# Prompt stick-breaking attention: transposes placed in free score columns, the running total added to the scores by a matmul

### Which function is being tuned?

```python
def _stick_breaking(q, k, v, q_pos, k_pos, bias):
    z = jnp.einsum('bqhd,bkhd->bhqk', q, k).astype(jnp.float32) / math.sqrt(HEAD_DIM)
    z = z + bias.astype(jnp.float32)[None, :, None, None]
    mask = (k_pos[None, :] < q_pos[:, None])[None, None]
    log_1m = jnp.where(mask, jax.nn.log_sigmoid(-z), 0.0)
    rest = lax.cumsum(log_1m, axis=3, reverse=True) - log_1m
    a = jnp.where(mask, jnp.exp(jax.nn.log_sigmoid(z) + rest), 0.0)
    return jnp.einsum('bhqk,bkhd->bqhd', a.astype(v.dtype), v)
```

### What was edited?

Four things change in the stage. (1) The running total is no longer turned into a scale factor: ScalarE copies it from PSUM as fp32r (`left`), VectorE forms from it an operand of high and low parts (`carry`), and TensorE adds it to the scores with two more matmuls in each step but a quarter's first (`behind`); ScalarE's weights wait for that. (2) The product with V adds up in PSUM over a quarter and is copied out once (`take_out`), in place of a scaling and an addition per step. (3) Transposes of Q and K, and of finished quarters, no longer take Z buffers of their own: they go into the columns that the narrow diagonal steps leave free. Q and K are loaded by quarters. (4) TensorE's order is now score(k+2), sums(k), weigh(k-1), behind(k), totals(k).

```diff
+def load_prompt_quarter(sp, t, held, p, Q, loaded):
     qk_in = held[:, :].rearrange("p (a n d) -> p a n d", a=2, d=P)
...
+    tiles = slice(Q * TILES // 4, (Q + 1) * TILES // 4)
+    for i, src in enumerate((t["q_sb"], flat(t["k_sb_p"]))):
+        rows = src.rearrange("(n p) c -> p n c", p=P)
+        sp.dma_start(qk_in[:, i, tiles, :], rows[:, tiles, p * P:(p + 1) * P]).then_inc(loaded[Q], 16)
...
+    NALL = NQ * PAIRS
+    EARLY = 2
+    PIECES = 3
...
+    def quarter(g):
+        return NQ * step(g)[0] + step(g)[1]
+    def closing(n):
+        return NP * (n // NQ) + max(i for i, x in enumerate(STEPS) if x[0] == n % NQ)
     def z(g):
...
+        return g % ZS
+    def fills_to(n):
+        return min(n, EARLY) if n <= EARLY else EARLY + PIECES * (n - EARLY)
+    def fill_at(g):
+        p, Q, j, s = step(g)
+        n = quarter(g) + EARLY
+        if s >= PIECES or n >= NALL:
+            return None
+        t0 = QT * (n % NQ)
+        a, b = ((0, 1), (1, 3), (3, 4))[s]
+        return fills_to(n) + s, n // NQ, t0 + a, t0 + b
+    def fill_cols(g):
+        c = first_col(g)
+        p, piece_p, a, b = fill_at(g)
+        return slice(c - (b - a) * P, c)
+    def turn_at(g):
+        n = quarter(g) - EARLY
+        return n if step(g)[3] == 0 and n >= 0 else None
...
-        E = m.sb("E", [P, 3, 512])
-        LE = m.sb("LE", [P, 2, 512])
+        gone_hi = m.sb("gone_hi", [P, 2, 512], F32R)
+        gone = m.sb("gone", [P, 2, 512], F32R)
+        low_row = m.sb("low_row", [P, 1])
...
+        def wait_free(eng, g):
+            if g < ZS:
+                if g > 0:
+                    eng.wait_ge(turn_lo, g)
                 return
...
+            eng.wait_ge(a_done, g - ZS + 1)
...
+                nc.gpsimd.memset(low_row[r:r + 32, :], -1.0 if r % DH else 0.0).then_inc(zeroed, 1)
...
+            def fill(g):
+                e, p, a, b = fill_at(g)
+                dve.wait_ge(turn_hi, e + 1)
+                cols = slice(a * P, b * P)
+                nc.vector.tensor_tensor(T_lo[:, p % 2, :, cols], Z[:, z(g), :, fill_cols(g)],
+                                        T_hi[:, p % 2, :, cols].bitcast(F32), ALU.subtract).then_inc(turn_lo, 1)
...
-            def scale(g):
...
-                    dve.wait_ge(E_done, scaled_to(g))
...
-            def add(g):
...
-                                            ALU.add).then_inc(acc_done, 1)
...
+            def carry(g):
+                c0 = first_col(g - 1)
+                dve.wait_ge(gone_hi_done, scaled_to(g))
+                if scaled_to(g) > 2:
+                    dve.wait_ge(behind_done, scaled_to(g) - 2)
+                nc.vector.scalar_tensor_tensor(out=gone[:, g % 2, c0:512], in0=gone_hi[:, g % 2, c0:512].bitcast(F32),
+                                               scalar=low_row[:, 0:1], in1=total[:, c0:512], op0=ALU.mult,
+                                               op1=ALU.add).then_inc(gone_done, 1)
+            def take_out(n):
+                dve.wait_ge(av_done, closing(n) + 1)
+                if n >= 2:
+                    dve.wait_ge(o_turned, n - 1)
+                nc.vector.tensor_copy(acc[:, n % 2, :], L[:, :]).then_inc(L_read, 1)
+            for n in range(EARLY):
+                first_fill(n)
+            for k in range(-2, G):
+                x = k + 2
+                if 0 <= k < G - 1 and step(k + 1)[3] > 0:
+                    carry(k + 1)
+                if x < G:
                     softplus(x, 0)
                     softplus(x, 1)
...
+                    if fill_at(x) is not None:
+                        fill(x)
+                if k > 0 and step(k)[3] == 0:
+                    take_out(quarter(k) - 1)
+                if x < G:
                     low(x, 0)
                     low(x, 1)
...
+            take_out(NALL - 1)
...
+            def put_out(n, slot):
+                p, Q = n // NQ, n % NQ
+                act.wait_ge(o_turned, n + 1)
                 if Q == 0 and p > 1:
...
+                    act.wait_ge(o_stored[p % 2], 16 * (p // 2))
+                nc.scalar.activation(o_out[:, p % 2, QT * Q:QT * Q + QT, :].rearrange("p (b n) d -> p b (n d)", b=2),
+                                     Z[:, slot, :, 0:2 * P], ACT.Copy).then_inc(o_copied, 1)
...
             def weights(g):
                 c = first_col(g)
                 act.wait_ge(sum_done, 2 * g + 2)
+                if step(g)[3] > 0:
+                    act.wait_ge(behind_done, scaled_to(g))
                 if g >= 2:
                     act.wait_ge(av_done, g - 1)
                 nc.scalar.activation(a[:, g % 2, :, c:512], Z[:, z(g), :, c:512], ACT.Exp).then_inc(a_done, 1)
                 c0 = first_col(g - 1)
                 act.wait_ge(total_done, totals_to(g - 1))
...
-                nc.scalar.activation(E[:, g % 3, c0:512], total[:, c0:512], ACT.Exp).then_inc(E_done, 1)
...
+                if scaled_to(g) > 2:
+                    act.wait_ge(gone_done, scaled_to(g) - 2)
+                nc.scalar.activation(gone_hi[:, g % 2, c0:512], total[:, c0:512], ACT.Copy).then_inc(gone_hi_done, 1)
+            for n in range(EARLY):
+                first_fill(n)
+            for k in range(-2, G):
+                x = k + 2
+                if x < G:
                     exp(x)
...
+                    if turn_at(x) is not None:
+                        put_out(turn_at(x), z(x))
+                    if fill_at(x) is not None:
+                        fill(x)
+                if k >= 0:
+                    weights(k)
+                if 0 <= k < G - 1 and step(k + 1)[3] > 0:
+                    left(k + 1)
+                if x < G:
                     ln(x)
...
+                if x == G:
+                    put_out(NALL - 2, z(G))
+            put_out(NALL - 1, z(G + 1))
...
+            def fill(g):
+                e, p, a, b = fill_at(g)
+                pe.wait_ge(pair_loaded[a // QT], 32 * (p + 1))
+                at = fill_cols(g).start
+                for i in range(2):
+                    for x in range(a, b):
+                        c = at + (x - a) * P
+                        tr = nc.tensor.transpose(Z[:, z(g), i, c:c + P], qk_in[:, i, x, :], ident[:, :])
+                tr.then_inc(turned, 1)
+            def turn_out(n, slot):
+                pe.wait_ge(L_read, n + 1)
+                for x in range(QT):
+                    tr = nc.tensor.transpose(Z[:, slot, x // 2, x % 2 * P:(x % 2 + 1) * P],
+                                             acc[:, n % 2, x * P:(x + 1) * P], ident[:, :])
                 tr.then_inc(o_turned, 1)
             def score(g):
                 c, (p, Q, j, s) = first_col(g), step(g)
...
+                wait_free(pe, g)
+                if turn_at(g) is not None:
+                    turn_out(turn_at(g), z(g))
+                if fill_at(g) is not None:
+                    fill(g)
+                if s == 0:
+                    pe.wait_ge(turn_lo, fills_to(quarter(g) + 1))
...
+            def behind(g):
+                c0 = first_col(g - 1)
+                pe.wait_ge(gone_done, scaled_to(g))
+                for h in range(2):
+                    r = slice(h * DH, (h + 1) * DH)
+                    mm = nc.tensor.matmul(Z[:, z(g), h, c0:512], lift_r[r, :], gone[r, g % 2, c0:512], start=False, stop=True,
+                                          skip_group_check=True)
+                mm.then_inc(behind_done, 1)
             def totals(g):
                 c, b, (p, Q, j, s) = first_col(g), g % 2, step(g)
                 if j == 0:
                     return
                 if scaled_to(g) > 0:
-                    pe.wait_ge(E_done, scaled_to(g))
+                    pe.wait_ge(gone_done, scaled_to(g))
                 for n, part in enumerate((sp_hi, sp_lo)):
                     for h in range(2):
                         mm = nc.tensor.matmul(total[:, c:512], all_r[:, h, :], part[:, b, h, c:512],
                 if p == 0 and s == 0 and Q < 2:
                     pe.wait_ge(v_loaded[Q], 16)
                 pe.wait_ge(a_done, g + 1)
...
-                    pe.wait_ge(L_read, g)
+                if s == 0 and quarter(g) > 0:
+                    pe.wait_ge(L_read, quarter(g))
                 for h in range(2):
                     mm = nc.tensor.matmul(L[h * DH:(h + 1) * DH, c:512], v_all[:, j, p * P + h * DH:p * P + (h + 1) * DH],
-                                          a[:, g % 2, h, c:512], start=True, stop=True, skip_group_check=True)
+                                          a[:, g % 2, h, c:512], start=(s == 0), stop=(j == 0), skip_group_check=True)
                 mm.then_inc(av_done, 1)
...
+            pe.wait_ge(ident_loaded, 16)
+            for n in range(EARLY):
+                first_fill(n)
+            pe.wait_ge(set_up, 14 + PAIRS)
+            for k in range(-2, G):
+                x = k + 2
+                if x < G:
                     score(x)
...
-                    sums(g)
-                    totals(g)
...
```

(161 more changed lines are left out.)

39 lines of the change are left out of this document (4 added, 35 removed).

### What did one profiled run look like?

How to read it: one execution, slowest core, us unless ns; L and a number is a source line. 1 busy time by engine, 2 the same in 40 slices (tenths; PEclk the granted TensorE clock), 3 DMA queues, 4 the chain that set the end, 5 groups by cost and what they waited for, 6 DMA issues and landing times. The chain is left out here.

```text
span 3201.8 us, 46967 instructions
## 1 busy us (share of the span) xinstructions
PE 2899.0 (91%) x17542; PEld 2086.6 (65%) x17542; DVE 1654.1 (52%) x2702; ACT 1464.1 (46%) x2550; POOL 632.9 (20%) x908
## 2 busy tenths in 40 slices
PE   7999989999899999998999958888888874799998
PEld 5888858887555555555888845555555441588887
DVE  2000032222687878887666636555555434666663
ACT  3222131111577777776556625555555423333332
POOL 0000001111222222221123343333333200000000
PEclk9999999999899999999999979999999886899999
DMA  6655765555201010103323339999999885333321
GB/s 203 210 206 210 242 207 184 183 209 184 82 1 40 1 40 1 44 8 93 80 55 81 90 117 421 420 420 420 420 420 420 334 343 212 130 105 104 105 85 41
DMA packets 209508, 574.12 MB, mean 179 GB/s; under 512 B 39840, under 2 KB 108928, under 8 KB 173472
## 3 DMA queue, kind: packets, MB, share of 16 engines
q0 software_dynamic: 45568, 348.22, 27.7%
q1 hardware_dynamic: 163744, 223.27, 21.3%
HBM read 494.67 MB, written 143.73 MB: 199 GB/s over the span
## 5 line engine op out<-in xcount | busy, mean ns | idle before, releaser
L1535 DVE COPY sbs_kT<-sbs_ps_T 128x512 f32<-128x512 f32 x256 | 270.6, 1092 | 270.2 <-PE sbs_ps_T L1697 269.9
L495 PE MATMUL proj_ps_G<-proj_w_hi,proj_xT_hi 128*128 128x512 f32 x1024 | 400.2, 391 | 1.6 <-DVE proj_xT_lo L352 1.6
L499 PE MATMUL proj_ps_G<-proj_w_hi,proj_xT_lo 128*128 128x512 f32 x1024 | 398.8, 389 | 0.0
L497 PE MATMUL proj_ps_G<-proj_w_lo,proj_xT_hi 128*128 128x512 f32 x1024 | 398.7, 389 | 0.0
L434 ACT ACTIVATE proj_out<-proj_ps_G,proj_stat 128x512 f32<-128x512 f32 (+1 forms) x136 | 93.4, 689 | 581.7 <-PE proj_ps_G L499 575.9
L1697 PE MATMUL sbs_ps_T<-held,sbs_k_ring 128*128 128x128 f32 x2048 | 279.6, 292 | 43.2 <-ACT sbs_kT L1618 39.7
L1697 PEld LDWEIGHTS sbs_ps_T<-held,sbs_k_ring 128*128 128x128 f32 x2048 | 247.5, 152 | 86.6 <-ACT sbs_kT L1618 42.1
L697 POOL CAST sbp_sp_hi<-sbp_sp 128x512 fp32r<-128x512 f32 (+3 forms) x320 | 172.3, 553 | 505.3 <-DVE sbp_sp L739 497.2
L1618 ACT ACTIVATE sbs_kT<-sbs_ps_T 128x512 f32<-128x512 f32 x256 | 260.0, 1115 | 5.7 <-PE sbs_ps_T L1697 5.1
L739 DVE SCALAR_TENSOR_TENSOR sbp_sp<-sbp_Z,sbp_el 128x512 f32<-128x512 f32 (+3 forms) x320 | 179.9, 603 | 121.6 <-ACT sbp_el L817 121.2
L495 PEld LDWEIGHTS proj_ps_G<-proj_w_hi,proj_xT_hi 128*128 128x128 f32 x1024 | 192.5, 188 | 41.6 <-DVE proj_xT_lo L352 1.8
(11 more groups left out here) (291 smaller groups left out, 5798.8 us busy)
## 6 DMA issues: line engine op xcount, KB each, us to landing
out_k_win_s<-in_cache_k_win POOLq DMA_DIRECT2D x16, 2044.0 KB
out_v_win_s<-in_cache_v_win POOLq DMA_DIRECT2D x16, 2044.0 KB
dls_k_in<-in_cache_k_win SPq DMA_DIRECT2D x16, 1024.0 KB, 10.4
dls_v_in<-in_cache_v_win SPq DMA_DIRECT2D x16, 1024.0 KB, 14.3
proj_out<-in_w_in SPq DMA_DIRECT2D x28, 512.0 KB, 4.9
merge_o<-scratch_o_dil SPq DMA_DIRECT2D x48, 256.0 KB, 4.6
proj_x_in<-in_x_prompt SPq DMA_DIRECT2D x16, 512.0 KB, 4.2
scratch_xT_hi<-proj_xT_hi SPq DMA_DIRECT2D x16, 512.0 KB, 4.7
```

Source lines behind the costliest of these rows:

```text
L495: nc.tensor.matmul(ps_G[0:n, g, :], xT_hi[:, slot, k, 0:n], w_hi[:, k, cols], start=(k == 0), stop=False)
L497: nc.tensor.matmul(ps_G[0:n, g, :], xT_hi[:, slot, k, 0:n], w_lo[:, k, cols], start=False, stop=False)
L499: mm = nc.tensor.matmul(ps_G[0:n, g, :], xT_lo[:, slot, k, 0:n], w_hi[:, k, cols], start=False, stop=(k == KC - 1))
L1535: nc.vector.tensor_copy(by_lane(kT[:, j, :, :])[:, :, i, :], ps_T[:, x % TB, :].rearrange("p (a n) -> p a n", a=PAIRS)).then_inc(kT_odd, 1)
```

### What were the times without the change?

| what | before |
|---|---|
| time, median of 3 runs | 3353.68 us (3348.5 to 3353.92) |
| span of the profiled execution | 3201.8 us |
| busy over the whole span: TensorE, VectorE, ScalarE, GpSimd | 2899.0, 1654.1, 1464.1, 632.9 us |
| from 1000 to 1400 us, by 100 us: TensorE busy | 95.01, 96.26, 96.77, 97.74 us |
| the same: granted TensorE clock, share of full speed | 0.97, 0.98, 1.00, 1.00 |
| the same: VectorE busy | 78.00, 80.79, 82.69, 80.89 us |
| the same: ScalarE busy | 71.61, 74.65, 75.51, 73.73 us |

### What did the forecast say?

The prediction took TensorE to bound the stage: 68 us for full-width turns plus 12 for narrow steps and quarter ends, less 25 for gaps, gave +55 us; rounded with about 3 us from the start, 3406 us, range 3374 to 3440.

### Faster or slower?

The kernel now needs 3.7% more time.

| what | before | after |
|---|---|---|
| time, median | 3351.6 us (4 runs) | 3472.55 us (4 runs, 3466.8 to 3486.23) |
| ratio of the times | | 1.0371, 95% interval 1.0345 to 1.0397 |
| stage: first and last start of the product with V | 824.8 and 1485.8 us | 824.7 and 1617.4 us |
| granted clock, from 800 us to the stage's end | 0.97 (690 us) | 0.93 (820 us) |

The change makes the kernel 3.7% slower, about 121 us by the medians. In the profiles the stage takes 132 us more; the profiled execution of after was the longest of its four. The spans of the two profiles can't be compared as a whole: the profiled execution of before is some 150 us shorter than its timed ones, because the paged stage, which the change doesn't touch, moved 420 GB/s there (2000 to 2400 us) and 341 GB/s in the profile of after (2130 to 2530 us).

A forecast was written before the change was run, and what follows sets the result against it.

The forecast's parts named there:

- TensorE bounds the stage, and VectorE's work lies off the path: Stage: TensorE starts follow without a gap, VectorE is busy about 80%; dropping its scaling and adding buys almost nothing.
- The turn of a full-width step: Loop turn in full-width steps: 4.81 us against 4.20, giving +68 us over the stage's 112 such steps.
- The chain of work that sets the turn: Full-width step: scores 1.13, sums 1.04, product with V 1.01, added pass 0.50, weights 1.03, handovers 0.1 us.
- both handovers: Full-width step: a term of 0.1 us in the summed turn, beside the added pass at 0.50 us.
- The second effect is larger in kind: Full-width step: weights (1.03 us) wait for the added pass; only totals (about 1.0 us) precede the score needing their buffer.
- The gaps and slow stretches: Stage: gaps from separate transposition slots and TensorE's slow running after them give back at most some 25 us.
- Narrow steps and quarter ends: Stage: the added pass in narrow steps and waits at quarter ends bring perhaps +12 us.

### Why was the prediction wrong in size?

The forecast was slower by about 55 us, 3406 us within 3374 to 3440; measured were 3472.55 us, 121 us slower than before. The direction held, the forecast size was under half of the measured one.

**The main cause** is TensorE's own work for the added pass: TensorE bounds the stage, and the change gives it one more pass in 144 of 160 steps. That pass alone, with an operand of zeros on the kernel before, made it slower by 2.4% (3433.07 against 3352.69 us, 80 us). The rest comes from its place: with the pass moved ahead of the product with V, the changed kernel falls from 1.0371 to 1.0186 of before, 1.85% or about 62 us. Two thirds of these come from a quarter's last step: moved ahead there alone, the kernel is at 1.0249. The moved transposes, the sum in PSUM and the lost work of VectorE together give back about 0.5% or 18 us, the difference of 1.0239 and 1.0186 (both runs have the pass and no wait for it in a full-width step). The old slots for transposes alone can account for that: with the pass on the kernel before, they bring 10.8 us of waits, and the granted clock from 840 us to the stage's end is 0.97; in the changed kernel with the pass moved ahead those waits are gone and the clock is 1.00. So 80 + 62 - 18 = 124 us, beside the 121 of the medians. The three steps lead from the one kernel to the other by way of these two runs, so their sum closes by construction and tests nothing.

**TensorE bounds the stage, and VectorE's work lies off the path.** Right: with the pass and VectorE's old work the full-width turn was 4.84 us, with the pass and without that work 4.81, both without a wait on TensorE.

**The turn of a full-width step, forecast as 4.81 us.** Measured 4.93, so 82 us over 112 steps where 68 were forecast. The chain of work that sets the turn was the right one: scores 1.12, sums 1.13, product 1.01, from the pass to the weights 0.59, weights 1.03, from their end to the next score 0.05. The sums were taken as 1.04 us, and the pass with both handovers as 0.60 where it took 0.64; these two terms make the 0.12 us.

**"The second effect is larger in kind": the wait for the weights.** Wrong. Of the 0.61 us by which the turn was to grow, the forecast gave the pass 0.34 us of TensorE and called the weights' wait for it the larger effect. With the pass ahead of the product with V, which leaves no wait, the turn fell only to 4.81 us, so the wait was worth 0.12 us; the pass costs 0.64 us of TensorE with no wait at all (4.84 against 4.20 us with the pass of zeros on the kernel before). Of these 0.64 us, 0.43 stand between the pass and the next start, and 0.2 with its neighbours: where a 64-row pass stands next to 128-row matmuls, the pair ahead and the pair behind take 0.56 or 0.57 us to the next start in place of 0.46 or 0.47. With 128-row passes between sums and totals the turn was 4.64 us, with the same passes and the product with V between them and the totals 4.84. So the turn came near its forecast with the sizes of its parts the wrong way round. The Trainium skill, in "TensorEngine Tiling (Array Packing)", section Key Properties, says that changing the tiling mode, and not just the tile, drains TensorE; the trace agrees in that each pair of matmuls next to such a change takes about 0.1 us longer.

**The gaps and slow stretches, forecast to give back some 25 us.** Wrong in sign, and the largest miss. The granted clock over the stage went from 0.97 to 0.93: 0.07 times 820 us is 57 us at full speed lost, where 0.03 times 690 was 21. What the forecast named did go: of the six waits of up to 1.82 us behind the old slots, 10.9 us in all, the changed kernel has none. The forecast overlooked that a quarter's last step has no totals, so that nothing stands between the pass and the score there and TensorE waits for the whole of the weights, 1.17 us. Six of the 16 quarters then began slowly, in the one looked at with at least 12 us at a clock of 0.50, the lower of TensorE's two levels (1.2 GHz). With the pass ahead of the product in that one step, the waits were 0.22 us and the clock 1.00 in every 100 us from 1000 to 1500; the stage in the profile fell from 793 to 747 us, the time by 31 to 41 us, of which the waits themselves are 12. The Trainium skill, in "TensorE: Matmul & The Clock Gate", section "What's actually happening", says that the low rate is the default and that activity lifts it; the trace agrees in that the clock fell to 0.50 behind idle time and, after 12 us in which TensorE was busy throughout, was 0.99 in the next 32 us.

**Narrow steps and quarter ends, forecast as 12 us.** Too little, for the same reason: together with the gaps and slow stretches they were forecast as 12 - 25 = -13 us, and in the profile the 132 us by which the stage grew, less the turn's 82, leave +50. About 46 of these went with the wait in a quarter's last step. A smaller one was not foreseen either: a quarter's first product with V waits for VectorE's copy of the quarter before, 7.1 us in nine waits. The narrow steps' own passes were not measured by themselves.

### What carries over to other kernels?

On an engine that bounds a stage, one more small pass costs its own time and the changes of shape around it: put matmuls of one shape side by side, and price a pass from the distance of starts at such a change, not from passes in line. When a consumer is made to wait for a later product, look for the step in which the work that covers it is missing (here the last of a quarter); such a wait may cost more than its length in clock (here 12 us of waits, and 31 to 41 us came back with them). Work taken from an engine off the path pays for none of this.

### What did the runs show of the hardware that was not expected?

- A change between 64-row and 128-row fp32r matmuls, or to the 128*64 product with V, adds about 0.1 us: pairs of 512 columns start 0.46 or 0.47 us after each other in line and 0.55 to 0.57 at a change. The weight load shows it too: that of the totals starts 0.23 us ahead of its matmul behind the sums in the kernel before (1455.43 and 1455.66 us), and with its matmul behind the 64-row pass in the kernel after (1567.95 and 1567.96).
- Idle times of 1.17 us, in a stretch that is else nearly without gaps, came with a clock of 0.50 for 12 us and more; the same kernel with 0.22 us there stayed at 1.00 from 1000 to 1500 us. Only six of the 16 quarters began with such a stretch: from first sums to first sums, their first turn took 6.4 to 6.9 us and their second 5.3, where most others took 3.9 and 3.8 to 4.9. Why these six stays open.
